# Recurrent mixer of a hybrid encoder: another PSUM bank for the square sums, and a small copy written as a maximum

## The edit

The square sums go to banks 4 and 5 in place of 5 and 6, and ScalarE reads them there. The second `outer` product goes to bank 6 in place of 4. The copy of 8 columns of the scan into `mid` becomes the maximum of these columns with themselves, the same values.

```diff
             def outer(n, h):
-                ps = take(("P", s, n, h), ("d_U", (s, n, h, 3)), 7 if h == 0 else 4)
+                ps = take(("P", s, n, h), ("d_U", (s, n, h, 3)), 7 - h)
...
             def square_sums(n):
                 pe.wait_ge("a_sq", (s, n))
                 for h in range(2):
-                    ps = take(("ss", s, n, h), ("a_rl", (s, n)), 5 + h)
+                    ps = take(("ss", s, n, h), ("a_rl", (s, n)), 4 + h)
...
-                e.activation(out=h_ri, in_=bank(5, 2), func=AF.Ln, bias=EPS, scale=1.0 / 128.0).then_inc(*inc("a_rl", (s, n)))
+                e.activation(out=h_ri, in_=bank(4, 2), func=AF.Ln, bias=EPS, scale=1.0 / 128.0).then_inc(*inc("a_rl", (s, n)))
...
-                e.tensor_copy(out=mid[:], in_=h_L[:, 63:1024:128]).then_inc(*inc("d_mid", (s, j)))
+                e.tensor_tensor(out=mid[:], in0=h_L[:, 63:1024:128], in1=h_L[:, 63:1024:128], op=ALU.max).then_inc(*inc("d_mid", (s, j)))
...
                 for h in range(2):
                     dve.wait_ge("h_P", (s, n, h))
-                    ps = bank(7 if h == 0 else 4)
+                    ps = bank(7 - h)
```

## The program it belongs to

```python
def _gla_chunk_step(state, inp):
    q, k, v, logg = inp                                        # (B, H, C, 128) each
    b = jnp.cumsum(logg, axis=2)                               # cumulative log forget within chunk
    o_inter = jnp.einsum('bhtk,bhkv->bhtv', q * jnp.exp(b), state)
    dec = jnp.where(tri, b[:, :, :, None, :] - b[:, :, None, :, :], -jnp.inf)
    attn = jnp.einsum('bhtk,bhsk,bhtsk->bhts', q, k, jnp.exp(dec))
    o_intra = jnp.einsum('bhts,bhsv->bhtv', attn, v)
    new_state = jnp.exp(b_last)[..., None] * state + jnp.einsum('bhsk,bhsv->bhkv', k * jnp.exp(b_last - b), v)
    return new_state, o_inter + o_intra

def hgrn2_mixer(h, w_in, w_out, g_norm, lb):
    q, f, i, og = jnp.split(h @ w_in, 4, axis=-1)
    g = lb + (1.0 - lb) * sigmoid(f)                           # forget gate; k = 1 - g, logg = log(g), q = silu(q)
    ...                                                        # scan of _gla_chunk_step over the chunks
    o = rmsnorm(o, g_norm.reshape(HG_HEADS, HG_DV))            # per-head RMSNorm
    return (o * silu(og)) @ w_out
```

## Where the time went without the edit

| | before |
|---|---|
| runs, us | 4012.6, 4008.05, 4517.08 |
| median, us | 4012.6 |
| the profiled execution's own time, us | 4012.3 |
| span of its slowest core, us | 4010.8 (the others 4000.1 to 4008.9) |
| TensorE (PE) busy | 3742.9 us, 93% |
| VectorE (DVE) busy | 1894.8 us, 47% |
| ScalarE (ACT) busy | 1240.5 us, 31% |
| GpSimd (POOL) busy | 327.0 us, 8% |

### Profiler output for the unedited kernel

One profiled execution on the slowest core, in us unless ns is written; L12 is line 12 of the kernel. 1 busy time (PEld: TensorE's weight loads), 2 busy tenths in 40 slices (PEclk: granted clock), 3 DMA queues, 4 the chain that ended last, 5 costly groups with the idle time before them and its releaser, 6 DMA issues.

```text
span 4010.8 us, 53314 instructions; the slowest of 8 cores (4000.1 to 4010.8 us)
## 1 busy us (share of the span) xinstructions
PE 3742.9 (93%) x18704; PEld 1747.3 (44%) x18704; DVE 1894.8 (47%) x3202; ACT 1240.5 (31%) x2229; POOL 327.0 (8%) x416
## 2 busy tenths in 40 slices
PE   6799999799999999999998999999999998999998
PEld 2343444343455544444443444444445553444443
DVE  4345643223377766422346565332256776533224
ACT  4223330211266643301024233201036663320102
POOL 0000000000023420000000000000003441000000
PEclk9899999899999999999999999999999999999999
DMA  7451121525211111322126201122221110112212
GB/s 154 100 105 43 32 43 32 110 38 105 43 32 22 22 43 22 75 41 43 32 37 184 54 32 32 32 43 37 38 43 22 22 30 35 33 32 43 41 34 84
DMA packets 85313, 204.95 MB, mean 51 GB/s; under 512 B 5568, under 2 KB 50752, under 8 KB 69184
## 3 DMA queue, kind: packets, MB, share of 16 engines
q0 software_dynamic: 34496, 142.62, 19.5%
q1 hardware_dynamic: 50560, 58.93, 5.0%
HBM read 293.79 MB, written 33.55 MB: 82 GB/s over the span
## 4 chain that ended last, share of the span: by engine, by line
PE 77%; DVE 10%; ACT 5%; issue 3%; DMA 3%; SPq 1%; DVEq 0%; ACTq 0%
PE ps L445 30%; PE ps L410 25%; PE ps L335 8%; PE ps L466 5%; PE ps L486 3%; DVE hT_sb L836 2%; DVE work L985 2%; PE ps L321 2%; DMA hat<-work 2%; ACT work L635 1%; DVE mid L991 1%; DVE work L1024 1%; ACT work L763 1%; ACT L763 1%; DVE work L1011 1%
## 5 line engine op out<-in xcount | busy, mean ns | idle before, releaser
L445 PE MATMUL ps<-hT_sb,slot 128*128 128x512 bf16 x5632 | 1218.7, 379 | 0.0
L410 PE MATMUL ps<-aT_sb,slot 128*128 128x512 bf16 x4864 | 1061.8, 380 | 6.3 <-DVE xT_sb L916 6.3
L445 PEld LDWEIGHTS ps<-hT_sb,slot 128*128 128x128 bf16 x5632 | 551.2, 98 | 665.4 <-issue 2.5
L410 PEld LDWEIGHTS ps<-aT_sb,slot 128*128 128x128 bf16 x4864 | 475.2, 98 | 577.4 <-issue 12.4
L939 DVE TENSOR_TENSOR aT_sb<-ps,work 128x512 bf16<-128x512 f32 x352 | 243.1, 691 | 949.4 <-PE ps L445 947.2
L916 DVE TENSOR_TENSOR xT_sb<-ps,xT_sb 128x512 f32<-128x512 f32 x640 | 432.9, 689 | 483.7 <-PE ps L410 483.7
L717 ACT ACTIVATE work<-ps 128x512 f32<-128x512 f32 x352 | 210.5, 598 | 1314.8 <-PE ps L445 1314.7
L635 ACT ACTIVATE work<-xT_sb 128x512 bf16<-128x512 f32 x432 | 237.6, 618 | 457.5 <-PE ps L321 393.2
L486 PE MATMUL ps<-hT_sb,slot 128*128 128x512 bf16 x1536 | 348.7, 381 | 0.0
L335 PE MATMUL ps<-hT_sb,slot 128*128 128x512 bf16 x1536 | 335.6, 381 | 3.6 <-DVE hT_sb L836 3.6
L836 DVE SCALAR_TENSOR_TENSOR hT_sb<-xT_sb,cst_sb,work 128x512 bf16<-128x512 f32 x368 | 252.1, 758 | 118.8 <-ACT work L644 118.8
(11 more groups left out here) (94 smaller groups left out, 2392.2 us busy)
## 6 DMA issues: line engine op xcount, KB each, us to landing
slot<-wp POOLq DMA_DIRECT2D x108, 1024.0 KB, 8.5
xT_sb<-xT SPq DMA_DIRECT2D x32, 512.0 KB, 13.9
hat<-work SPq DMA_DIRECT2D x128, 128.0 KB, 7.3
slot<-hat POOLq DMA_DIRECT2D x16, 1024.0 KB, 5.1
outT<-xT_sb SPq DMA_DIRECT2D x32, 512.0 KB, 5.2
slot<-wp POOLq DMA_DIRECT2D x16, 768.0 KB, 8.3
work<-memT SPq DMA_DIRECT2D x4, 1024.0 KB, 6.1
work<-xT SPq DMA_DIRECT2D x2, 2048.0 KB, 10.9
```

What stands on the lines that cost most here:

```text
L410: mm = e.matmul(ps, lhsT=slot[:, kc, mo * 128:(mo + 1) * 128], rhs=aT[:, kc, tsl(tt)], start=(kc == 0), stop=(kc == nkc - 1))
L445: mm = e.matmul(ps, lhsT=slot[:, kc, co:co + 128], rhs=hT[:, kc, tsl(tt)], start=(kc == 0), stop=(kc == 7))
```

## Forecast, written ahead of the run

The prediction took VectorE's chain to q2, not TensorE, to bound the recurrent steps. Maximum 0, banks 0 in steady steps, perhaps 1 us at each sequence's end: 4012 - 2 = 4010 us, range 3990 to 4018.

## Measured

New time over old: 1.0078, so slower.

The changed kernel is slower: 1.0078 times the time of before, 95% interval 1.0054 to 1.0102. Its undisturbed times are 4041.2, 4041.2, 4041.4 and 4042.5 us against 4008.1 and 4012.6 us; one die of this chip at times runs at a lower clock for a whole execution, whatever the kernel, and such executions are left out of every ratio here. The prediction was 4010 us, with a range to 4018, so the time lies 23 us above the range.

What follows compares the result with a forecast made beforehand.

Steps and rivals of the forecast that it cites:

- TensorE's wait of 0.86 us a step for the read of the square sums: Recurrent steps, before the closing products: this wait goes, about 0.86 us a step, and TensorE waits before attend instead.
- the bank part: New banks for square sums and second outer product, in the recurrent mixer's steady steps: alone worth about 0.
- the new orders of banks: Outer 1 behind the second mask, closing behind the last state update: they need results about 2 us old, adding nothing.
- the maximum waits out GpSimd's multiply: VectorE's 8-column operation in each recurrent step: waits for the 2.39 us GpSimd multiply as the copy did, worth 0.
- The strongest other way: Recurrent steps: the maximum escapes GpSimd's multiply, saving 30 x 1.6 = 48 us, giving 3964 us; chance 15%.
- A slower outcome: Recurrent steps: the new bank order holds up the closing products by 0.5 us a step, giving 4027 us.
- Perhaps 1 us was to be gained at each sequence's end: End of each of the two sequences: one wait goes, saving perhaps 1 us each.

## Review

### Why the prediction was wrong, and where it was right

The main cause of the outcome: in about two steps of three TensorE's granted clock falls to half (0.50) for attend and the 8 projections behind it, because the bank change moved one of TensorE's waits next to another. The projections took 374.0 us in place of 348.7 and the matmuls of attend 5.3 us more, in a span that grew by 28.9 us. With TensorE's wait for the read of the square sums put back ahead of the closing products, and both changes kept, the kernel took 4013 to 4016 us in place of 4041; with four needless matmuls per step in the idle place it took 4013 to 4019 us. With the new banks and the old copy it took 4044 to 4046 us.

- The prediction held that the new banks take away TensorE's wait of 0.86 us a step for the read of the square sums, and that TensorE waits as long ahead of the next attend instead. Right in the main: in one sequence 12.0 us of waits went, and 16.6 us came. They came ahead of the transposes, just before attend, and the wait of 0.94 us ahead of attend itself stayed.
- It held that the bank part alone is worth about 0. This is the step that failed. It took a moved wait for a free one, since the chain through VectorE sets the step's length and does not pass the closing products. But that chain holds attend and the projections behind it, and the prediction let them cost what they had cost before. In 20 of the 30 steps (19 more than before the change), a pause of 0.99 to 1.45 us, 0.61 us of transposes and a pause of 0.72 to 0.95 us were followed by lengthened projections: 8 of them took about 3.2 us in place of 1.89. Such a step took 20.5 to 21.2 us from transposes to transposes, where one without a fall took 19.3 (19.2 in place of 17.5 in the first of a sequence). Where the sum had 0 for the banks in the steady steps, the runs showed 29 us (span 4039.7 against 4010.8).
- It held that the new orders of banks ask for results that are old enough, so that they add nothing. Right: with the wait put back and the new banks kept, the ratio to before was 1.0005 (0.9991 to 1.0018).
- It held that the maximum waits out GpSimd's multiply as the copy did, and adds nothing. Right: a median of 2069 ns in place of 2070, and with the maximum and the old banks the kernel took 4012.1 us, though this is a single time. With half the multiply the maximum and the copy fell to 990 and 986 ns. The Trainium skill, in "SBUF — State Buffer", section "SBUF: two separate sides", says that VectorE and GpSimd share a pair of ports under an exclusive lock, and that an operation with two SBUF inputs takes it too against a GpSimd operation that reads SBUF; these times agree.
- The strongest other way, at 15%, was that the maximum escapes this wait, 3964 us. It did not happen. When the wait was cut by 1.08 us a step, the kernel took 3982 to 3988 us, 0.9927 of before, about what 30 steps of 1.08 us less give (32 us).
- A slower outcome was named, 4027 us, by which the new order of banks holds up the closing products. The kernel was slower by another mechanism, and the closing products started without a wait. That outcome had been given no chance of its own, and its time lay outside the stated range of 3990 to 4018 us.
- Perhaps 1 us was to be gained at each sequence's end. It was not seen: the spread of the runs is larger.

The trace of the kernel before had shown the price once. In nearly all its steps TensorE went from the projections into the transposes without a wait. In the first step of the second sequence it had both pauses, and the projections behind them were lengthened (start us, us, engine, line, operation, idle time before it):

```profile
3018.73 0.61 PE L503 MATMUL ps<-identb,work 128*128 128x128 bf16 x8 [0.99 <-DVE work L1019]
...
3020.06 0.19 PE L512 MATMUL ps<-work 128*128 128x64 bf16 x1 [0.73 <-DVE work L1024]
...
3021.13 3.53 PE L486 MATMUL ps<-hT_sb,slot 128*128 128x512 bf16 x8
```

From 3021.4 to 3024.4 us the granted clock was 0.50. The bank change made this rare pair of pauses the rule.

What stays open: which steps fall. One with pauses of 1.18 and 0.94 us kept the clock, another with 1.07 and 0.94 us lost it. In the first step of the second sequence, the kernel before lengthened its projections behind pauses of 0.99 and 0.73 us, and the one with the wait put back kept them at 1.89 us behind 1.01 and 0.72 us.

### What to carry to other kernels

A wait of TensorE off the critical chain has a place as well as a length: before moving one, look at what other waits TensorE has nearby, and at the granted clock in that stretch. If a change makes the same matmuls slower, ask for the clock by stretches of a few us; a wait put back, or cheap matmuls in the gap, shows in one run whether the pause is the cause. And an operation of 8 columns that takes 2.07 us here and 0.17 us there is waiting: look at what ends with it on another engine, and shorten or move that. The form with two SBUF inputs waited just as long as the copy.

### What the runs showed of the hardware that was not expected

- TensorE's granted clock fell to 0.50 for about 3.4 us with no long pause before it: 1.19 us idle, 0.61 us of transposes, 0.94 us idle. In the 20 steps with a fall the longest single pause was 1.45 us. With 1.03 us of added matmuls ahead of the transposes, which left pauses of 0.31 and 0.94 us in the step shown, no step had lengthened projections.
- A two-input operation of 8 columns on VectorE waited for the end of a GpSimd multiply of 2.39 us that had begun 0.41 us before it (start 1311.08, end 1313.09, against 1310.67 and 1313.06), just as the copy did.
